# Expert rows gathered as U-V pairs of 8 KB, and coefficients made one place at a time

## The chip, the cores and the metric

One NeuronCore of one Trainium2 chip runs the whole program in a single launch. The metric is the device time of that core in microseconds (us). Lower is better. All data are float32.

## The reference, cut to what matters

Two token sets go through two layers: 128 context tokens and 512 latent tokens, each of width 1024. A layer mixes tokens (gated linear attention beside Fourier mixing) and then mixes channels with a PEER block, which is what the change touches:

```python
qry = (x @ w_query).reshape(n, 8, 2, 128)            # 8 heads, 2 half keys
s   = einsum('nhpd,hpkd->nhpk', qry, sub_keys)       # scores against 2 x 128 sub keys
# top 16 of each half, top 16 of their sums -> idx (n, 8, 16), w = softmax(top_s)
a    = gelu(einsum('nd,nhkd->nhk', xb, expert_u[ib]))  # one U row per choice
coef = w * a
out  = einsum('nhk,nhkd->nd', coef, expert_v[ib])      # one V row per choice
```

So each token chooses 8 x 16 = 128 experts of 16384 and needs, for each, one row of expert_u and one of expert_v, 4 KB each. A tile of 128 tokens has 128 "places"; in a place, each of its 128 tokens (one a partition) works on one of its choices. The context is 1 tile, the latents are 4 tiles: 128 and 512 places in each of 2 layers, 1280 places in all, each with 1 MB of rows (512 KB of U, 512 KB of V).

## The kernel before, in words

The order of the work on each engine is fixed when the program is built. Each part of the work (a Python generator) yields planned times, and `weave` merges the parts of an engine by those times; an engine then runs its list strictly in order, with semaphore waits in it. Planned times order, they do not delay. `weave` pairs the parts like this: the token mixer of the latents runs beside the PEER block of the context in both layers (`mix(l, LAT)` with `context_sums(l)`), and the latents' PEER block of layer 0 beside the token mixer of the context of layer 1 (`latent_sums(0)` with `mix(1, CTX)`). The latents' PEER block of layer 1 has nearly nothing beside it.

POOL (GpSimd) issues all gathers, in `gather(l, s)`: for place p an indirect DMA brings 128 U rows (512 KB) into one of a ring of buffers (line 709), and in the same step another brings the V rows of place p - 8 (line 716; `LAG` = 8). The U ring has 4 buffers for the context and 6 for the latents, the V ring 4 for both. A gather is held until the buffer's last reader is done: `s_dot` for U, `s_pv` for V.

VectorE (DVE) does `dot`: the row of U times the token's x, summed to one number, `araw` (line 1698). ScalarE (ACT) takes the GELU of four places at once (`gelu`, groups of `GS` = 4), DVE multiplies by the softmax weights (`coefficients`, line 1704).

- Context: DVE also adds coefficient times V row to `acc` (line 1747), in `context_sums`, for place p - 8 right after the dot of place p. The planned spacing of places is `CTX_PLACE` = 4.4 us in layer 0 and 6.0 us in layer 1, up to the planned time `CTX_BEND` = 480, and 2.3 us after it (about 64 places in layer 0, 53 in layer 1). The stage after the bend is the one in which the mixer of the latents merges its branches (eight steps z, planned 20 us apart; line 744 for the products on TensorE, lines 1590 and 1592 for DVE's part). TensorE may begin step z + 1 only when DVE has merged step z - 1.
- Latents: ACT writes four diagonal matrices at once (`diag`, two such groups in turn), and TensorE (PE) multiplies each with the V rows and sums over the 128 places of the tile in one accumulator (`latent_sums`, line 744). The order on PE puts group n of four places at the planned time of place 4n + 4 plus 8 us; places are planned 2.6 us apart.

While the latents' sums run, DVE also chooses the experts of the next heads (`choose`, in units of 64 places, the first two of 32), and POOL may gather a place only when the unit that holds it has been chosen.

SyncE loads weights through four 8 KB slots a partition; a matrix row of those is 8 KB or 4 KB a partition.

Of the kernel before, what the change touches and what calls it, by code (L numbers as in the profile page):

```python
# [28 lines left out]
P = 128  # L29
# [24 lines left out]
WIDE, NARROW = 4, 4  # L54
NWIDE = WIDE * TOPK
# [8 lines left out]
GS = 4  # L64
U_RING, V_RING = (4, 6), (4, 4)
LAG = 2 * GS
# [17 lines left out]
SLOTS = 4  # L84
# [118 lines left out]
def lat_place(p):  # L203
    return LAT_AT + LAT_PLACE * p
# [24 lines left out]
def exp_group(u):  # L229

    first, pace = unit_piece(u)
    return -int(-(first + pace * PIECES[UNITS[LAT][u][2]][1] - 6.0) // GS) + 1


EXP_AFTER = {exp_group(u): u for u in range(1, len(UNITS[LAT]))}


def lat_added(n):
    return lat_place(GS * n + GS) + 8.0
# [23 lines left out]
def laid_out(inputs):  # L263
# [32 lines left out]
    for name in ("w_af", "w_ab", "state_gla", "expert_u", "expert_v"):  # L296
        out[name] = f[name]
    out["consts"], out["fourier"] = constants()
# [3 lines left out]
def build(nc, x_prompt, x_sample, vectors, w_mod_first, w_mod_turned, cond_rows, w_qk, w_v, w_r, w_lr, w_u, w_zg, w_zf, w_gla_out, w_four_out, w_out,  # L302
          w_query, sub_keys, w_af, w_ab, state_gla, expert_u, expert_v, consts, fourier, y_prompt, y_sample, new_state):

    u_rows = expert_u.rearrange("l e d -> (l e) d")
    v_rows = expert_v.rearrange("l e d -> (l e) d")
# [28 lines left out]
    araw = [place(f"araw{i}", [P, GS]) for i in range(3)]  # L335
    gel = [place(f"gel{i}", [P, GS]) for i in range(3)]
    coef = [place(f"coef{i}", [P, GS]) for i in range(3)]
# [80 lines left out]
    peer[CTX].u = [place(f"ubuf{i}_ctx", [P, D], at=e) for i in range(U_RING[CTX])]  # L418
    peer[CTX].v = [place(f"vbuf{i}_ctx", [P, D], at=e) for i in range(V_RING[CTX])]
# [29 lines left out]
    xnat0 = place("xnat0", [P, KC, P], at=e)  # L449
    peer[LAT].u = [place(f"ubuf{i}_lat", [P, D], at=e) for i in range(U_RING[LAT])]  # L450
    peer[LAT].v = [place(f"vbuf{i}_lat", [P, D], at=e) for i in range(V_RING[LAT])]
    diag = [place(f"diag{i}", [P, GS, P], at=e) for i in range(2)]
# [14 lines left out]
    with ExitStack() as ctx:  # L467
# [30 lines left out]
        s_gu = [[sem(f"u_rows{i}_of{s}_gathered") for i in range(U_RING[s])] for s in range(2)]  # L498
        s_gv = [[sem(f"v_rows{i}_of{s}_gathered") for i in range(V_RING[s])] for s in range(2)]
# [31 lines left out]
        s_dot, s_gel, s_coef, s_diag = sem("dots_done"), sem("gelu_done"), sem("coef_ready"), sem("diagonals_ready")  # L531
# [43 lines left out]
        def place_of(l, s):  # L575
            return (l * (NT[0] + NT[1]) + s * NT[0]) * PICKS

        def ring_no(l, s, p):
            return l * NT[s] * PICKS + p
# [95 lines left out]
        def _(pool):  # L675
# [16 lines left out]
            def gather(l, s):  # L692

                p_end, lag = NT[s] * PICKS, LAG
                ring_u, ring_v, index = U_RING[s], V_RING[s], peer[s].idx
                for p in range(p_end + lag):
                    if p < p_end:
                        n = ring_no(l, s, p)
                        if s == LAT and p in UNIT_AT[s]:
                            hold(pool, s_idx, unit_no(l, s) + UNIT_AT[s][p] + 1)  # L700
                        if (l, s) == (0, LAT) and p in LATE_KEYS_AT:
                            if LATE_KEYS_AT[p] == 0:
                                hold(pool, s_x1[CTX], 2 * KC)
                            load_keys(1, CTX, [LATE_KEYS_AT[p]] if LATE_KEYS_AT[p] else [0, 1])
                        if s == LAT and p in KEYS_AT:
                            load_keys(l, s, [KEYS_AT[p]])
                        if p >= ring_u:
                            hold(pool, s_dot, place_of(l, s) + p - ring_u + 1)
                        pool.indirect_dma_start(peer[s].u[n % ring_u][:, :], None, u_rows, bass.IndirectOffsetOnAxis(  # L709
                            ap=index[:, p // PICKS, p % PICKS:p % PICKS + 1], axis=0)).then_inc(s_gu[s][n % ring_u], 16)  # L710
                    p -= lag
                    if p >= 0:
                        n = ring_no(l, s, p)
                        if p >= ring_v:
                            hold(pool, s_pv[s], n - ring_v + 1)
                        pool.indirect_dma_start(peer[s].v[n % ring_v][:, :], None, v_rows, bass.IndirectOffsetOnAxis(  # L716
                            ap=index[:, p // PICKS, p % PICKS:p % PICKS + 1], axis=0)).then_inc(s_gv[s][n % ring_v], 16)

            for l in range(DEPTH):
# [5 lines left out]
                gather(l, CTX)  # L725
# [12 lines left out]
                gather(l, LAT)  # L738
# [3 lines left out]
        def _(pe):  # L742
# [329 lines left out]
            def latent_sums(l):  # L1072
                s, p1 = LAT, peer[LAT]
                groups = NT[s] * PICKS // GS
                per_tile = PICKS // GS
                for n in range(groups):
                    yield lat_added(n)
                    t = n // per_tile
                    if n == 0:
                        pe.wait_ge(s_x1[LAT], (l + 1) * KC)  # L1080
                    if n % per_tile == 0 and t >= 1:
                        pe.wait_ge(s_on2, tile_no(l, s, t))
                    pe.wait_ge(s_diag, l * groups + n + 1)
                    for j in range(GS):
                        p = n * GS + j
                        r = ring_no(l, s, p)
                        pe.wait_ge(s_gv[s][r % V_RING[s]], gathered(V_RING[s], r))
                        for q in range(2):
                            last = mm(pair[1][:, q * 512:(q + 1) * 512], diag[n % 2][:, j, :],
                                      p1.v[r % V_RING[s]][:, q * 512:(q + 1) * 512], p % PICKS == 0, p % PICKS == PICKS - 1)  # L1090
                        last.then_inc(s_pv[s], 1)
                    if n % per_tile in (0, 4) and t >= 1:
                        half = n % per_tile // 4
                        if half:
                            pe.wait_ge(s_xu[s], 2 * tile_no(l, s, t - 1) + 1)
                        else:
                            need(pe, s_xu[s], 2 * tile_no(l, s, t - 1))
                        turn_out(l, s, t - 1, half, out_nat[t - 1])
                for half in range(2):
                    yield lat_added(groups) + 4.0 * half  # L1100
# [25 lines left out]
        def _(act):  # L1126
# [159 lines left out]
            def gelu(l, s, n):  # L1286
                act.wait_ge(s_dot, place_of(l, s) + (n + 1) * GS)
                af(gel[n % 3][:, :], araw[n % 3][:, :], ACT.Gelu_apprx_tanh).then_inc(s_gel, 1)
# [548 lines left out]
```

## Time and profile before

| | |
|---|---|
| Time, median of 3 runs | 4938.96 us (4937.1 to 4948.52) |
| Profiled execution: its span, first to last instruction | 4933.1 us |
| Profiled execution: its own time | the page gives only its span; the median stands 5.9 us above it |
| Mean granted TensorE clock | 0.947 |
| PE busy | 3932.0 us (80%) |
| DVE busy | 3078.9 us (62%) |
| ACT busy | 1199.2 us (24%) |
| POOL busy | 2831.9 us (57%) |
| DMA | 1585.40 MB, mean 321 GB/s |
| Chain that ended last | PE 20%, DMA 18%, issue 5%, POOL 3% (the chain is followed back only through the later part of the span) |

Busy time counts an engine's own instructions; for POOL an indirect DMA counts while its descriptors are made, and not while the data move. "DMA share" in a stretch is the mean busy share of the 16 DMA engines. The stages, in us from the span's start: the context's sums of layer 0 from 427 to 922 (the bend at about 695), the latents' sums of layer 0 from 1090 to 2690, the context's sums of layer 1 from 2698 to 3273 (the bend at about 3090), the latents' sums of layer 1 from 3455 to 4905.

### The profile page before, as it was taken

To read this page: it belongs to the slowest core of one execution; us is meant where nothing else is said; L and a number is where in the kernel's file an instruction comes from. 1 tells how busy PE (TensorE), PEld (TensorE's weight loads), DVE (VectorE), ACT (ScalarE), POOL (GpSimd) and SP (SyncE) were. 2 spreads that over 40 slices of the span, in tenths; PEclk is the share of its full clock that TensorE was granted. 3 is DMA by queue.
4 is the path that set the end of the run, shared out by engine and by line. 5 is a ranking of instruction groups with operands and counts; after the bars stand their busy time and mean duration, and the time that the engine had idled before them with its cause. 6 is when DMAs were issued, how large, how long until landed. Compare 5 with 4: busy or idle time off the path is not lost.

```text
span 4933.1 us, 40947 instructions
## 1 busy us (share of the span) xinstructions
PE 3932.0 (80%) x11544; PEld 1863.3 (38%) x11544; DVE 3078.9 (62%) x6951; ACT 1199.2 (24%) x2524; POOL 2831.9 (57%) x2642
## 2 busy tenths in 40 slices
PE   5798889889777777788776787999787777777776
PEld 3674444334333333344342454444332222222222
DVE  8637898775556556555655777852557566566653
ACT  2433333211223222232111343231112111111111
POOL 0001556317677677777766444630767777777775
PEclk8798889999999999999999898999999999999999
DMA  8653889758999999999988766962889999999997
GB/s 306 230 180 144 295 312 389 272 199 318 345 365 358 356 379 379 379 400 400 380 327 336 254 230 238 369 242 79 313 333 379 367 384 383 370 398 383 389 392 299
DMA packets 425891, 1585.40 MB, mean 321 GB/s; under 512 B 47680, under 2 KB 55360, under 8 KB 408640
## 3 DMA queue, kind: packets, MB, share of 16 engines
q0 software_dynamic: 376800, 1394.77, 74.8%
q1 hardware_dynamic: 44256, 183.81, 10.0%
q10 hardware_dynamic: 4608, 4.20, 0.3%
q8 instruction: 92, 1.51, 0.1%
q14 instruction: 135, 1.11, 0.1%
HBM read 1577.87 MB, written 4.72 MB: 321 GB/s over the span
## 4 chain that ended last, share of the span: by engine, by line
PE 20%; DMA 18%; issue 5%; POOL 3%; DVE 2%; ACT 1%; DVEq 1%; ACTq 0%; POOLq 0%
PE pair L744 19%; DMA vbuf_lat<-in_expert_v,idx_lat 17%; POOL ubuf_lat L709 2%; POOL vbuf_lat L716 1%; DVE acc L1747 0%; PE pair L880 0%; PE pair L885 0%; DMA ubuf_ctx<-in_expert_u,idx_ctx 0%; DVE ubuf_ctx L1698 0%; DMA ubuf_lat<-in_expert_u,idx_lat 0%; ACT L1128 0%; DVEq L1569 0%; DVE hist_lat L1566 0%; DVEq L1741 0%; ACT on_lat L1128 0%
## 5 line engine op out<-in xcount | busy, mean ns | idle before, releaser
L744 PE MATMUL pair<-vbuf_lat,diag 128*128 128x512 f32 x4096 | 2036.2, 629 | 706.6 <-DMA vbuf_lat<-in_expert_v,idx_lat 674.6
L744 PEld LDWEIGHTS pair<-vbuf_lat,diag 128*128 128x128 f32 x4096 | 731.8, 195 | 1946.4 <-DMA vbuf_lat<-in_expert_v,idx_lat 1042.3
L716 POOL DMA_INDIRECT vbuf_lat<-in_expert_v,idx_lat x1024 | 1133.9, 1107 | 464.8 <-issue 220.1
L1698 DVE CUSTOM_DVE_ANT_0 ubuf_lat<-hT,ubuf_lat 128x1024 f32<-128x1024 f32 x768 | 936.1, 1224 | 702.2 <-DMA ubuf_lat<-in_expert_u,idx_lat 698.1
L709 POOL DMA_INDIRECT ubuf_lat<-in_expert_u,idx_lat x1024 | 1089.9, 1064 | 376.8 <-issue 226.2
L744 PE MATMUL pair<-hT,slot 128*128 128x512 f32 (+1 forms) x2048 | 578.3, 442 | 24.4 <-DVE hT L1428 15.9
L1128 ACT ACTIVATE diag<-cst,coef 128x128 f32<-128x128 f32 x1024 | 326.6, 390 | 1004.4 <-DVE coef L1704 1000.4
L709 POOL DMA_INDIRECT ubuf_ctx<-in_expert_u,idx_ctx x256 | 292.3, 1142 | 482.7 <-DVE araw L1698 307.3
L1698 DVE CUSTOM_DVE_ANT_0 ubuf_lat<-xnat,ubuf_lat 128x1024 f32<-128x1024 f32 x256 | 312.0, 1224 | 250.4 <-DMA ubuf_lat<-in_expert_u,idx_lat 248.3
L744 PEld LDWEIGHTS pair<-hT,slot 128*128 128x128 f32 x2048 | 319.2, 196 | 275.4 <-issue 262.4
L1128 ACT ACT_TABLE_LOAD x318 | 408.0, 1283 | 31.9 <-DVE mT_lat L1592 15.2
L744 PE MATMUL pair<-hT,wraw 128*128 128x128 f32 (+1 forms) x1280 | 358.5, 437 | 5.6 <-ACT fourT_lat L1128 4.4
L1747 DVE SCALAR_TENSOR_TENSOR acc<-vbuf_ctx,coef,acc 128x1024 f32<-128x1024 f32 x254 | 326.3, 1284 | 47.1 <-DMA vbuf_ctx<-in_expert_v,idx_ctx 26.8
L716 POOL DMA_INDIRECT vbuf_ctx<-in_expert_v,idx_ctx x256 | 272.8, 1065 | 123.4 <-issue 73.3
L1698 DVE CUSTOM_DVE_ANT_0 ubuf_ctx<-hT,ubuf_ctx 128x1024 f32<-128x1024 f32 x256 | 311.8, 1220 | 31.7 <-DMA ubuf_ctx<-in_expert_u,idx_ctx 27.1
L1128 ACT ACTIVATE gel<-araw 128x4 f32<-128x4 f32 x320 | 65.0, 204 | 1011.4 <-DVE araw L1698 983.0
L744 PEld LDWEIGHTS pair<-hT,wraw 128*128 128x128 f32 x1280 | 199.2, 194 | 167.7 <-issue 159.2
L744 PE MATMUL pair<-slot,hT 128*128 128x256 f32 x640 | 149.8, 396 | 0.0
L744 PEld LDWEIGHTS pair<-slot,hT 128*128 128x128 f32 x640 | 125.6, 198 | 25.0 <-issue 6.5
L744 PE MATMUL pair<-mT_lat,wraw 128*128 128x512 f32 x256 | 112.3, 601 | 18.2 <-DVE mT_lat L1592 18.2
L690 POOL DMA_DIRECT2D skT_lat<-in_sub_keys x16 | 9.2, 575 | 196.8 <-DVE xT L1596 122.8
L682 POOL DMA_DIRECT2D modw<-in_w_mod_turned x28 | 14.8, 531 | 182.6 <-DVE modT L1446 182.6
(313 smaller groups left out, 3148.7 us busy)
## 6 DMA issues: line engine op xcount, KB each, us to landing
slot<-in_w_query SPq DMA_DIRECT2D x32, 1024.0 KB, 5.6
modw<-in_w_mod_turned POOLq DMA_DIRECT2D x28, 1024.0 KB, 5.7
slot<-in_w_qk SPq DMA_DIRECT2D x16, 1024.0 KB, 6.8
slot<-in_w_v SPq DMA_DIRECT2D x16, 1024.0 KB, 5.9
slot<-in_w_r SPq DMA_DIRECT2D x16, 1024.0 KB, 7.9
wraw<-in_w_zg SPq DMA_DIRECT2D x32, 512.0 KB, 6.5
wraw<-in_w_zf SPq DMA_DIRECT2D x32, 512.0 KB, 6.5
wraw<-in_w_gla_out SPq DMA_DIRECT2D x32, 512.0 KB, 6.5
```

Source lines behind the costliest of these rows:

```text
L682: pool.dma_start(buffers[m % MOD_RING][:, :, :], w_mod_turned[l, j]).then_inc(s_modw[m % MOD_RING], 16)
L690: pool.dma_start((context_area(l) if s == CTX else peer[s]).skT[h % 2][:, :, :], sub_keys[l, h]).then_inc(s_skey[h % 2], 16)
L709: pool.indirect_dma_start(peer[s].u[n % ring_u][:, :], None, u_rows, bass.IndirectOffsetOnAxis(ap=index[:, p // PICKS, p % PICKS:p % PICKS ...
L716: pool.indirect_dma_start(peer[s].v[n % ring_v][:, :], None, v_rows, bass.IndirectOffsetOnAxis(ap=index[:, p // PICKS, p % PICKS:p % PICKS ...
L744: return pe.matmul(out, lhsT, rhs, start=first, stop=last)
L1128: return nc.scalar.activation(out, in_, fn, **kw)
L1698: v.tensor_tensor_reduce(rows_of, x, rows_of, 1.0, 0.0, ALU.mult, ALU.add, araw[n % 3][:, p % GS:p % GS + 1]).then_inc(s_dot, 1)
L1747: last = stt(acc[:, :], row, coef[n % 3][:, j:j + 1], acc[:, :], ALU.mult, ALU.add)
```

## The change

The host lays U and V rows of an expert side by side, one row of 8 KB, and one indirect DMA a place brings both into a pair buffer. The rings are replaced: four pair buffers for the context; for the latents six in layer 0, and in layer 1 seven from the start and eleven from place 64 on, the last four of them in the weight slots, which by then are free (POOL waits for that once). A fixed plan (`pair_plan`) says which buffer a place takes and which place frees it. A pair is free when its V half has been used, so the U half is held as long.

In the context, V rows are added two places behind the dots (`LAG` = 2, before 8). ACT now makes coefficients place by place: GELU of one column, a drain, and a copy scaled by the weight; `coefficients` on DVE and the semaphore between them go away. For the latents ACT then writes one diagonal, of two in turn (before two groups of four), and TensorE's place is planned 3 us after the dot's (before 10.6 to 18.4 us after it). The semaphore of the dots is split in one for the context and one for the latents. Two tiles (`xnat0`, `diag`) move to other addresses.

```diff
-GS = 4
-U_RING, V_RING = (4, 6), (4, 4)
-LAG = 2 * GS
+CTX_PAIRS = 4
+PAIRS = 6
+JOINED = ((), ((0, 1), (64, SLOTS)))
+DIAGS = 2
+ARAWS = 8
+LAG = 2
...
+def lat_added(p):
+    return lat_place(p) + 3.0
+
+def pair_plan(l):
+    free, before, plan = [(n, None) for n in range(PAIRS)], PAIRS, []
+    for p in range(NT[LAT] * PICKS):
+        for at, more in JOINED[l]:
+            if p == at:
+                free = [(before + n, None) for n in range(more)] + free
+                before += more
+        buffer, freed_by = free.pop(0)
+        free.append((buffer, p))
+        plan.append((buffer, freed_by))
+    return plan
...
+    out["expert_uv"] = np.concatenate([f["expert_u"], f["expert_v"]], 2)
...
+            def gather_context(l):
+                for p in range(PICKS):
+                    n = place_of(l, CTX) + p
+                    if p >= CTX_PAIRS:
+                        hold(pool, s_pv[CTX], n - CTX_PAIRS + 1)
+                    pool.indirect_dma_start(uv_ctx[n % CTX_PAIRS][:, :, :].rearrange("p a d -> p (a d)"), None, uv_rows, ...)
...
+            def gather_latents(l):
+                for p in range(NT[LAT] * PICKS):
+                    if p in UNIT_AT[LAT]:
+                        hold(pool, s_idx, unit_no(l, LAT) + UNIT_AT[LAT][p] + 1)
...
+                    if (p, SLOTS) in JOINED[l]:
+                        hold(pool, s_qm, 2 * (2 * l + LAT + 1) * PH)
+                    buffer, freed_by = PAIR_PLAN[l][p]
+                    if freed_by is not None:
+                        hold(pool, s_pv[LAT], place_of(l, LAT) + freed_by + 1)
+                    pool.indirect_dma_start(uv[buffer][:, :, :].rearrange("p a d -> p (a d)"), None, uv_rows, ...)
...
+            def coefficient(l, s, p):
+                c = slice(p % ARAWS, p % ARAWS + 1)
+                act.wait_ge(s_dot[s], place_of(l, s) + p + 1)
+                af(gel[s][:, c], araw[s][:, c], ACT.Gelu_apprx_tanh)
+                act.drain()
+                return af(coef[s][:, c], gel[s][:, c], ACT.Copy, scale=peer[s].wts[:, p // PICKS, p % PICKS:p % PICKS + 1])
...
                 for p in range(places):     # ACT, latents
+                    yield lat_place(p) + 1.4
...
+                    coefficient(l, s, p)
...
+                    act.drain()
+                    if p >= DIAGS:
+                        act.wait_ge(s_pv[s], p0 + p - DIAGS + 1)
+                    af(diag[p % DIAGS][:, :], ident, ACT.Copy, scale=coef[s][:, c:c + 1]).then_inc(s_diag, 1)
...
                     q = p - LAG             # DVE, context
                     if q >= 0:
+                        c = coef[s][:, q % ARAWS:q % ARAWS + 1]
                         dve.drain()
+                        dve.wait_ge(s_coef, place_of(l, s) + q + 1)
+                        row = uv_ctx[(place_of(l, s) + q) % CTX_PAIRS][:, 1, :]
...
+                    dve.wait_ge(s_guv[buffer], PAIR_LANDED[l][p])     # DVE, latents
+                    if p >= ARAWS:
+                        dve.wait_ge(s_diag, place_of(l, s) + p - ARAWS + 1)
```

## Rows read from the trace of the kernel before

**Rows 1.** The page, busy time, share of the span, instructions.
```profile
PE 3932.0 (80%) x11544; PEld 1863.3 (38%) x11544; DVE 3078.9 (62%) x6951; ACT 1199.2 (24%) x2524; POOL 2831.9 (57%) x2642
```
**Rows 2.** Busy time (x instructions) by stretch: PE, PEld, DVE, ACT, POOL, clock, DMA share, GB/s.
```profile
427.00:695.00 268.00, 220.64 (x779) 123.68 (x777) 215.87 (x309) 93.89 (x132) 133.53 (x120) 0.88 0.75 266
695.00:905.00 210.00, 203.04 (x485) 94.23 (x486) 174.94 (x233) 65.96 (x96) 142.45 (x132) 0.98 1.00 400
...
1500.00:2500.00 1000.00, 783.24 (x2508) 379.98 (x2509) 568.82 (x1494) 264.49 (x631) 727.09 (x662) 0.97 0.98 380
...
3090.00:3273.00 183.00, 180.07 (x429) 81.23 (x428) 149.05 (x197) 58.80 (x83) 116.97 (x108) 1.00 0.95 378
...
3455.00:3660.00 205.00, 168.19 (x436) 75.51 (x435) 107.70 (x290) 39.09 (x100) 138.74 (x126) 0.96 0.86 311
3660.00:4905.00 1245.00, 913.21 (x1867) 319.86 (x1866) 740.30 (x1866) 196.54 (x605) 949.50 (x903) 0.99 0.99 381
```
**Rows 3.** POOL's groups, 3660 to 4905: count, busy us, mean ns, idle before.
```profile
L716 POOL DMA_INDIRECT vbuf_lat<-in_expert_v,idx_lat x456 | 501.6, 1100 | 152.1 <-issue 87.1 <-PE pair L744 64.7 <-DVE araw L1698 0.3
L709 POOL DMA_INDIRECT ubuf_lat<-in_expert_u,idx_lat x447 | 448.7, 1004 | 138.4 <-issue 87.1 <-PE pair L744 51.2
```
**Rows 4.** POOL's instructions in order of time, near 4816.
```profile
4815.41 0.94 POOL L716 DMA_INDIRECT vbuf_lat<-in_expert_v,idx_lat  x1 [0.31 <-issue]
4816.66 1.01 POOL L709 DMA_INDIRECT ubuf_lat<-in_expert_u,idx_lat  x1 [0.30 <-PE pair L744]
4817.98 0.94 POOL L716 DMA_INDIRECT vbuf_lat<-in_expert_v,idx_lat  x1 [0.30 <-issue]
```
**Rows 5.** DMA view of 4750 to 4850, where only 4 KB rows move.
```profile
DMA packets 11233, 40.93 MB, mean 409 GB/s; under 512 B 1247, under 2 KB 1247, under 8 KB 11230
...
q0 software_dynamic: 11230, 40.90, 102.4%
```
**Rows 6.** DMA view of 1015 to 1020, where mostly 8 KB rows move.
```profile
DMA packets 320, 2.11 MB, mean 422 GB/s; under 512 B 45, under 2 KB 45, under 8 KB 80
...
q0 software_dynamic: 320, 2.11, 103.0%
```
**Rows 7.** POOL's groups, 1500 to 2500, one of two.
```profile
L716 POOL DMA_INDIRECT vbuf_lat<-in_expert_v,idx_lat x328 | 355.7, 1084 | 160.2 <-issue 78.6 <-PE pair L744 61.3 <-DVE araw L1698 20.2
```
**Rows 8.** DVE's groups for the context, 695 to 905.
```profile
L1747 DVE SCALAR_TENSOR_TENSOR acc<-vbuf_ctx,coef,acc 128x1024 f32<-128x1024 f32 x66 | 84.8, 1285 | 14.5 <-DMA vbuf_ctx<-in_expert_v,idx_ctx 9.6 <-issue 0.4
L1698 DVE CUSTOM_DVE_ANT_0 ubuf_ctx<-hT,ubuf_ctx 128x1024 f32<-128x1024 f32 x66 | 80.5, 1220 | 6.9 <-DMA ubuf_ctx<-in_expert_u,idx_ctx 6.9
```
**Rows 9.** The dots of the context: group of 3090 to 3273, and first and last start.
```profile
L1698 DVE CUSTOM_DVE_ANT_0 ubuf_ctx<-hT,ubuf_ctx 128x1024 f32<-128x1024 f32 x53 | 64.6, 1220 | 4.2 <-DMA ubuf_ctx<-in_expert_u,idx_ctx 4.1
...
L1698 DVE CUSTOM_DVE_ANT_0 ubuf_ctx<-hT,ubuf_ctx x256: 1160/1219/1242, 442.2 to 3255.9; 128x1024 f32<-128x1024 f32 x128
```
**Rows 10.** Plain loads of two sizes, KB each, median us to landing (3405 to 3411, 3310 to 3328).
```profile
slot<-in_w_query SPq DMA_DIRECT2D x1, 1024.0 KB, 4.7
...
wraw<-in_w_out SPq DMA_DIRECT2D x3, 512.0 KB, 3.5
```
**Rows 11.** Landing of the context's V gathers: 440 to 560, 695 to 905, whole span.
```profile
DMA to landing us min/median/max: 4.9/6.3/10.6
...
DMA to landing us min/median/max: 5.3/8.6/12.5
...
DMA to landing us min/median/max: 4.2/7.1/12.5
```
**Rows 12.** ACT's instructions by tile, 1500 to 2500: duration ns min/median/max.
```profile
L1128 ACT ACTIVATE diag<-cst,coef x328: 384/387/405, 1500.6 to 2497.3; 128x128 f32<-128x128 f32 x164
L1128 ACT ACTIVATE gel<-araw x81: 187/205/206, 1502.9 to 2482.5; 128x4 f32<-128x4 f32 x81
L1128 ACT ACT_TABLE_LOAD  x78: 1283/1283/1283, 1520.1 to 2424.5; - x78
```
**Rows 13.** ACT's waits for PE, 1500 to 2500: total us, times, longest us.
```profile
ACT sg_ctx L1128 <- PE pair L744: 48.3, 8, 8.2
...
ACT on_ctx L1128 <- PE pair L885: 35.6, 4, 14.2
```

More of the change, by code:

```diff
@@ L82 @@
 C_W = 2432
-SLOTS = 4
 WCOLS = 256
@@ L226, in unit_piece, with exp_place, pair_landings @@
     return start + 1.5, (length - 4) / PIECES[UNITS[LAT][u][2]][0]
-def exp_group(u):
+def exp_place(u):
     first, pace = unit_piece(u)
[L232 to L239, printed above, removed]
+    return -int(-(first + pace * PIECES[UNITS[LAT][u][2]][1]) // 1) + 1
+EXP_AFTER = {exp_place(u): u for u in range(1, len(UNITS[LAT]))}
+def lat_added(p):
[11 more added lines that the diff above has]
+    return plan
+PAIR_PLAN = [pair_plan(l) for l in range(DEPTH)]
+def pair_landings():
+    landed, values = {}, []
+    for plan in PAIR_PLAN:
+        values.append([])
+        for buffer, _ in plan:
+            landed[buffer] = landed.get(buffer, 0) + 16
+            values[-1].append(landed[buffer])
+    return values
+PAIR_LANDED = pair_landings()
 def ctx_place(l, p):
@@ L448, in build @@
     peer[LAT].idx = place("idx_lat", [P, NT[LAT], PICKS], U32, at=e)
[L449 to L452, printed above, removed]
+    uv = [place(f"uvbuf{i}", [P, 2, D], at=e) for i in range(PAIRS)]
+    diag_at = [zone + 24576]
+    diag = [place(f"diag{i}", [P, P], at=diag_at) for i in range(DIAGS)]
+    assert diag_at[0] <= area[CTX].end
+    uv.append(place("uvbuf_low", [P, 2, D], at=q))
+    xnat0 = place("xnat0", [P, KC, P], at=[zone + 20480])
+    assert q[0] <= zone + 20480
+    uv += [place(f"uvbuf_slot{i}", [P, 2, D], at=[slots_at + i * SLOT]) for i in range(SLOTS)]
     assert e[0] <= end, (e[0], end)
@@ L1072, in latent_sums @@
             def latent_sums(l):
[L1073 to L1079, printed above, removed]
+                s, p0, places = LAT, place_of(l, LAT), NT[LAT] * PICKS
+                for p in range(places):
+                    yield lat_added(p)
+                    t = p // PICKS
+                    if p == 0:
                         pe.wait_ge(s_x1[LAT], (l + 1) * KC)
-                    if n % per_tile == 0 and t >= 1:
+                    if p % PICKS == 0 and t >= 1:
                         pe.wait_ge(s_on2, tile_no(l, s, t))
[L1083 to L1093, printed above, removed]
+                    buffer, _ = PAIR_PLAN[l][p]
+                    pe.wait_ge(s_guv[buffer], PAIR_LANDED[l][p])
+                    pe.wait_ge(s_diag, p0 + p + 1)
+                    for q in range(2):
+                        last = mm(pair[1][:, q * 512:(q + 1) * 512], diag[p % DIAGS][:, :],
+                                  uv[buffer][:, 1, q * 512:(q + 1) * 512], p % PICKS == 0, p % PICKS == PICKS - 1)
+                    last.then_inc(s_pv[s], 1)
+                    if p % PICKS in (3, 19) and t >= 1:
+                        half = p % PICKS // 16
                         if half:
```

152 lines of the change are left out of this document (53 added, 99 removed).

## The prediction

> **What bounds the kernel now.** I read the busy time by stretch first, cut at the stages of the sums, since the page's shares mix them: POOL's 57% [rows 1] is an average over stages in which it does nothing and stages in which it never stops.
>
> In the latents' sums of layer 1 after the first 64 places (3660 to 4905) PE is busy 913 us of 1245 and DVE 740 us, and the DMA share is 0.99 [rows 2]. POOL shows 950 us there, yet its 903 gathers are each preceded by a gap: 152.1 + 138.4 us of idle beside 501.6 + 448.7 us of work [rows 3], 1241 us of 1245 in all. The gap is 0.30 us each time [rows 4], whoever is named for it. So POOL never waits: 903 gathers are 451.5 places, 2.76 us a place, which is two gathers of 1.10 and 1.00 us and two gaps. In the quietest piece the spacing from one V gather to the next is 4817.98 - 4815.41 = 2.57 us [rows 4], and there the DMA moves 409 GB/s at a share of 102% [rows 5]: 1.049 MB a place at 409 GB/s is 2.56 us. The two limits lie close: DMA at 2.56, POOL somewhat above it on average.
>
> In the latents' sums of layer 0 (1500 to 2500) 328 places take 1000 us [rows 7], 3.05 us each, with a DMA share of 0.98 and 380 GB/s [rows 2]. The places' own rows are 344 MB of the 380; 36 MB are weights. POOL's 662 instructions with their gaps of 0.30 make 727 + 199 = 926 us. Here DMA and POOL both run near full, with small stalls.
>
> In the context's sums after the bend (695 to 905, and 3090 to 3273) PE is busy 203 of 210 and 180 of 183 us [rows 2]: the mixer's products are the bound. DVE is close behind, 175 of 210 us, of which the context takes 84.8 + 80.5 [rows 8].
>
> **The change, part by part.**
>
> *POOL.* One gather a place for two: 1280 instructions fewer. Alone with its gap a gather costs 1.24 to 1.40 us [rows 3, 4], below the 2.5 us that the data need, so POOL drops out. Its instruction still writes 128 rows; a price for rows of 8 KB isn't shown. Bounds: as now (1.0 us), or twice (2.0 us, still under 2.5 with the gap). I take as now; either is hidden.
>
> *The packets.* With 8 KB rows the DMA moved 422 GB/s at a share of 103% [rows 6], with 4 KB rows 409 at 102% [rows 5]: a place falls from 2.56 to 1.049/0.422 = 2.48 us. The Trainium skill, "DMA: Bandwidth & Descriptors", section "SWDGE vs HWDGE vs iDMA", gives a packet as at most 4096 bytes preferably; by that rule the long rows would be cut and nothing of the 0.08 us would come. Rows 6 speak against it: 240 of their 320 packets are 8 KB or more.
>
> *Latents, layer 1.* The first 64 places (3455 to 3660, DMA share 0.86 [rows 2]) stand beside the query products; I leave them. For the other 448, eleven buffers allow 8 MB and more on the way, so I expect the DMA's own pace, 2.48, and 0.03 for the ends of units, where POOL must wait for the choice: 448 x (2.76 - 2.51) = 112 us gained. Ends: 0.12 a place (54) if the small stalls stay, 0.28 (125) if none does.
>
> *Latents, layer 0.* The floor is 2.48 us of rows plus 36 MB of weights over 328 places at 409 GB/s, 0.27 us: 2.75 against 3.05. Over 384 places that is 115 us. But six pairs give less room than it seems: a pair is held from its gather to its product, at least 4.2 + 1.2 (landing; see below), 1.3 (dot), about 1.0 (ACT) and 2.0 (PE), plus 0.3, some 10 us, of the 6 x 2.48 = 14.9 that the ring gives. That leaves 4.9 us for lateness of DVE, ACT or PE alike; today a V buffer has 4 x 2.56 = 10.2 against 4.2 + 2.0 + 0.3, 3.7 us, but for PE's lateness alone. I take 60% of the floor's gain, 70 us. Ends: all of it (115), or a loss of 20 (the rival on ACT).
>
> *ACT.* A place costs GELU 0.2, scaled copy about 0.2 (priced like the GELU), diagonal 0.39 [rows 12] and two drains, some 1.0 us; ACT is busy 264 of 1000 us now [rows 2], so it has room. GELU every place instead of every fourth means more switches with the mixer's Exp. A table load is 1.28 us and there were 78 in 1000 us [rows 12], at most two for each group of 81; in the context's stages the GELU comes four times as often between the steps of the mixer, whose chain runs through ACT. I put 10 us a layer there, between 0 and 50 (40 loads of 1.28). Behind ACT's new wait for the dot of each place stand the mixer's copies and Exps, for which PE and DVE wait, and behind its wait for PE two places back the next GELU; both are short while all engines keep to the plan. The Trainium skill, "ScalarE: Activation LUTs", section "What ACT_TABLE_LOAD costs", has 1283 ns for the load, as the trace, and 2.66 us for a whole switch with its drain, which no row here shows apart; by it those 10 us would be 21.
>
> *The context's loop.* This is the price of the change. Gather p + 4 may start when the V rows of place p are added, which now happens after the dot of place p + 2; it must land before the dot of place p + 4. Two spacings of places are therefore no less than one dot and addition, (84.8 + 80.5)/66 = 2.50 us [rows 8], plus the way L from release to landing. With t the spacing: 2t >= 2.5 + L. Before, eight halves and eight places of lag let the DVE run at 2.5 us. L is not in the trace. From below: the shortest half, 4.2 [rows 11], plus 1.2 for the doubled bytes (4.7 against 3.5 us for plain loads of 1024 and 512 KB [rows 10]), plus 0.3: 5.7. From above: the median after the bend, 8.6 [rows 11], plus 1.2 and 0.3: 10.1. But 8.6 arises with up to eight halves on the way; now at most two or three pairs are, and DVE idles while POOL issues. The nearer row is the early stage's median of 6.3 [rows 11], in which a V half already stands behind its U half. I take L = 6.3, t = 4.4.
>
> After the bend a place takes 210/66 = 3.18 us in layer 0 [rows 2, 8] and (3255.9 - 3090)/53 = 3.13 in layer 1 [rows 9]. 64 x (4.4 - 3.18) = 78 and 53 x (4.4 - 3.13) = 67 us more. PE is nearly full there and may run only one merge step ahead of DVE, so all but that slack (about 17 us, of the plan) reaches the end, twice: 145 - 34 = 111. Before the bend layer 0 is planned at 4.4, just what the loop can do: 0 here, and 64 us for each us that t is above. Layer 1 is planned at 6.0 and has room.
>
> *At nothing.* DVE loses the `coefficients` (0.16 us in four places); the waits on `s_diag` eight places back lie behind six or more buffers; moved tiles cost nothing.
>
> **The sum.** -112 - 70 + 111 + 20 = -51 us on the profiled execution of 4933 (span), and the median of the runs is 5.9 us above that span: 4939 - 51 = 4888.
>
> **The rivals.**
> 1. *The context's loop is slower and decides (slower).* The change's loss in the context is 181t - 665 (64 + 53 places after the bend, 64 before it; 78 + 67 - 34 + 20 = 131 at 4.4); it reaches the 182 us gained at t = 4.68, L = 6.9, only 0.6 us above my value. With L = 7.4 (a quarter of the way to the loaded end) t = 4.95 and the loss is 231: 4939 - 182 + 231 = 4988. For it: landings have medians of 7.1 over the span [rows 11], and DVE has other work and PE waits in its list. Against it: with fewer bytes on the way they should shorten.
> 2. *Both good ends.* L = 5.7, t = 4.1: 59 + 51 - 14 = 96; latents -125 and -115: 4795. For it: POOL and DMA were full [rows 3, 5].
> 3. *ACT starves PE in layer 0.* ACT waits for PE within the mixer up to 14.2 us [rows 13]; today eight diagonals cover that, then two (5 us). Layer 0 gains nothing and loses 20: 4888 + 90 = 4978. Against it: ACT arrives early because it runs ahead of PE, and then no longer can.
> 4. *8 KB rows move as two packets* (the change doesn't do what it says): a place then costs what it does in rows 5 without one of the two sets of small packets, some 2.55 us, so 832 x 0.07 = 58 us of the gain are missing: 4946. Against it rows 6.
>
> **How the numbers follow.** Forecast 4888, chance 0.48, own range 4840 to 4935. Rival 1: 0.22, rival 2: 0.15, rival 3: 0.10, rival 4: 0.05. What a measurement can tell from no change is 0.3%, 15 us. Faster: 0.41 of the forecast's, 0.15 of rival 2, 0.01 each of rivals 3 and 4: 0.58. Same: 0.04 + 0.01 + 0.01 + 0.03 = 0.09. Slower: 0.03 + 0.21 + 0.08 + 0.01 = 0.33. The range goes from rival 2 to just over rival 1, 4790 to 5010.
>
> **What would show it.** POOL's instructions near 1360 and its busy time halved; a spacing of gathers near 2.5 us and over 410 GB/s in layer 1 after place 64; in the context after the bend DVE waiting 1.5 to 2 us for each pair and places 4.4 us apart, with PE waiting for the merges, which it doesn't now; landings of pairs near 6 us there. I am wrong if PE stays full after the bend (the loop is hidden), if landings stay over 7 us (rival 1), if PE waits for `diag` by more than 50 us in layer 0 (rival 3), or if the pace of layer 1 stays at 2.56 or more.

## The result and the profile after

The changed kernel takes 4997.43 us (median of 4 runs, 4989.69 to 5006.92), the kernel before on the same chip 4943.74 (4 runs): ratio 1.0097, 95% interval 1.0074 to 1.0119. It is slower by 1%, where the forecast was 4888 and faster. The time is that of rival 1, the context's loop (4988). The profiled executions have spans of 5005.1 and 4933.1 us, 72 us apart where the medians are 54 apart: the profiled execution of the changed kernel is the slowest of its four, so the stretches below may overstate the loss by some 18 us in all.

From the page of the changed kernel: the busy line that answers to [rows 1], the granted TensorE clock in 40 equal slices of the span (tenths of full speed), and two groups of the context.

```profile
span 5005.1 us, 44176 instructions
PE 3936.2 (79%) x11544; PEld 1893.1 (38%) x11544; DVE 3071.5 (61%) x6631; ACT 1850.9 (37%) x4776; POOL 1638.3 (33%) x1362
PEclk8898778779999899989999889888999999999999
L731 POOL DMA_INDIRECT uvbuf_ctx<-in_expert_uv,idx_ctx x256 | 257.4, 1005 | 1202.9 <-DVE acc L1769 998.8
L1726 DVE CUSTOM_DVE_ANT_0 uvbuf_ctx<-hT,uvbuf_ctx 128x1024 f32<-128x1024 f32 x256 | 313.3, 1224 | 418.5 <-DMA uvbuf_ctx<-in_expert_uv,idx_ctx 415.6
```

PE and DVE are busy for the same time; POOL has 1280 instructions fewer and ACT 650 us more. The last two lines are the finding in short: POOL sat 1203 us idle ahead of the context's gathers, 999 of them until an addition had freed a pair, and DVE 416 us ahead of the dots until the pair had landed.

Where the 72 us come from is read off the starts of the dots, which mark the stages (before, after, and the experiment `halves` of the next section; us; the last row makes each column up to its span):

| stretch | before | after | after - before | halves |
|---|---|---|---|---|
| context 0: first dot to dot 64 (the bend) | 263.8 | 326.6 | +62.8 | 271.5 |
| context 0: dot 64 to last | 198.2 | 313.4 | +115.2 | 204.6 |
| latents 0: first to last dot | 1578.4 | 1480.8 | -97.6 | 1483.1 |
| context 1: first dot to dot 75 (the bend) | 383.5 | 432.7 | +49.2 | 397.8 |
| context 1: dot 75 to last | 166.5 | 257.5 | +91.0 | 171.1 |
| latents 1: first to last dot | 1428.5 | 1313.5 | -115.0 | 1312.5 |
| all that lies between and around | 914.1 | 880.6 | -33.5 | 880.2 |

The context's loop loses 318 us, the latents gain 213 and the joints between stages 33. The latents' last dots stand nearer to what follows (45.3 us from the last dot to the end before, 29.9 after; 33.4 to the context's first dot of layer 1 before, 18.8 after). That the dots no longer run ahead of the V rows is the likely reason; no run isolates it.

By stretch, columns as in [rows 2]; the four rows are context 0 before and after the bend, latents 0, latents 1.

```profile
439.00:765.00 326.00, 232.99 (x781) 135.35 (x781) 229.48 (x306) 128.91 (x254) 61.14 (x61) 0.79 0.66 233
765.00:1079.00 314.00, 206.70 (x445) 88.96 (x443) 169.78 (x209) 85.25 (x190) 63.27 (x63) 0.83 0.70 251
1640.00:2750.00 1110.00, 916.72 (x2872) 451.67 (x2871) 688.47 (x1771) 492.50 (x1392) 456.54 (x390) 0.94 0.98 396
3850.00:4950.00 1100.00, 851.01 (x1781) 304.42 (x1780) 711.97 (x1721) 419.62 (x1344) 645.17 (x438) 0.99 1.01 417
```

After the bend PE is busy 206.7 us, much as before (203.0 in [rows 2]), but in 314 us instead of 210: two thirds busy where it was full, and at a granted clock of 0.83 where it had 0.98. The DMA moves 251 GB/s where it moved 400. No engine is busy for the whole of this stretch, so it is a loop of waits. The waits of 765 to 1079 (total us, times, longest):

```profile
POOL uvbuf_ctx L731 <- DVE acc L1769: 233.3, 59, 9.3
...
DVE uvbuf_ctx L1726 <- DMA uvbuf_ctx<-in_expert_uv,idx_ctx: 137.8, 54, 6.1
PE pair L778 <- DVE mT_lat L1623: 73.7, 5, 17.8
```

It runs POOL, DMA, DVE, POOL, and PE waits 73.7 us outside of it, in five steps of the merge. One turn, first on DVE, then on POOL, in order of time:

```profile
882.68 1.22 DVE L1726 CUSTOM_DVE_ANT_0 uvbuf_ctx<-hT,uvbuf_ctx 128x1024 f32<-128x1024 f32 x1 [3.80 <-DMA uvbuf_ctx<-in_expert_uv,idx_ctx]
...
884.00 1.28 DVE L1769 SCALAR_TENSOR_TENSOR acc<-uvbuf_ctx,coef_ctx,acc 128x1024 f32<-128x1024 f32 x1
887.51 1.22 DVE L1726 CUSTOM_DVE_ANT_0 uvbuf_ctx<-hT,uvbuf_ctx 128x1024 f32<-128x1024 f32 x1 [2.22 <-DMA uvbuf_ctx<-in_expert_uv,idx_ctx]
...
892.26 1.23 DVE L1726 CUSTOM_DVE_ANT_0 uvbuf_ctx<-hT,uvbuf_ctx 128x1024 f32<-128x1024 f32 x1 [2.14 <-DMA uvbuf_ctx<-in_expert_uv,idx_ctx]
```
```profile
886.10 0.94 POOL L731 DMA_INDIRECT uvbuf_ctx<-in_expert_uv,idx_ctx  x1 [5.47 <-DVE acc L1769]
890.93 0.94 POOL L731 DMA_INDIRECT uvbuf_ctx<-in_expert_uv,idx_ctx  x1 [3.90 <-DVE acc L1769]
```

The addition ends at 884.00 + 1.28 = 885.28, POOL's gather starts at 886.10 (0.82 later), and the dot that needs those rows starts at 892.26: L = 6.98 us. Two places are 892.26 - 882.68 = 9.58 us = 2.60 of DVE's work + 6.98, so a place is 4.79. Over all 117 places after the two bends, counted from the trace, DVE's part (start of the dot to end of the addition) is 2.61 us and L is 7.34 in the mean, 6.88 in the median. (2.61 + 7.34)/2 = 4.98 us a place, and the dots stand 4.98 us apart in layer 0 (313.5 us over 63 spans) and 4.95 in layer 1 (257.5 over 52). The prediction's law 2t = 2.5 + L holds; its L was 6.3.

The landings of the pairs, from issue, 765 to 1079, 3201 to 3459 and the whole span; they answer to [rows 11]:

```profile
DMA to landing us min/median/max: 5.4/5.8/9.4
...
DMA to landing us min/median/max: 5.3/6.0/8.4
...
DMA to landing us min/median/max: 5.3/5.7/18.5
```

And the latents. The DMA view of 4700 to 4800, answering to [rows 5]:

```profile
DMA packets 5786, 42.13 MB, mean 421 GB/s; under 512 B 645, under 2 KB 645, under 8 KB 645
...
q0 software_dynamic: 5782, 42.08, 101.2%
```

8 KB rows move at 421 GB/s where 4 KB rows moved at 409, in half the packets (5786 for 11233). A place now takes 2.527 us in layer 1 after place 64, before 2.742.

### The profile page after: what moved, and what is told of

Same layout as the page of the kernel before. It is cut to its first block, busy times and chain, and to the rows that moved or that the text cites. A ratio compares the mean times of both kernels' runs of the same rounds, so it can differ in the third digit from the quotient of the medians.

```text
span 5005.1 us, 44176 instructions
## 1 busy us (share of the span) xinstructions
PE 3936.2 (79%) x11544; PEld 1893.1 (38%) x11544; DVE 3071.5 (61%) x6631; ACT 1850.9 (37%) x4776; POOL 1638.3 (33%) x1362
## 4 chain that ended last, share of the span: by engine, by line
DMA 34%; PE 24%; DVE 13%; issue 9%; POOL 6%; ACT 5%; DVEq 2%; ACTq 1%; POOLq 0%
PE pair L778 23%; DMA uvbuf<-in_expert_uv,idx_lat 16%; DMA uvbuf_ctx<-in_expert_uv,idx_ctx 12%; DMA uvbuf_slot<-in_expert_uv,idx_lat 4%; POOL uvbuf L750 4%; DVE acc L1769 3%; DVE uvbuf_ctx L1726 3%; ACT L1158 2%; POOL uvbuf_slot L750 2%; DVE uvbuf L1726 1%; DMA uvbuf_low<-in_expert_uv,idx_lat 1%; ACT diag L1158 1%; DVEq L1763 1%; PE pair L914 1%; ACT coef_lat L1158 1%
## 5 line engine op out<-in xcount | busy, mean ns | idle before, releaser
L778 PE MATMUL pair<-uvbuf,diag 128*128 128x512 f32 x3240 | 1583.7, 626 | 387.9 <-ACT diag L1158 386.4
L750 POOL DMA_INDIRECT uvbuf<-in_expert_uv,idx_lat x810 | 1029.9, 1271 | 1195.1 <-PE pair L778 897.2
L1726 DVE CUSTOM_DVE_ANT_0 uvbuf<-hT,uvbuf 128x1024 f32<-128x1024 f32 x593 | 725.7, 1225 | 587.8 <-DMA uvbuf<-in_expert_uv,idx_lat 575.8
L778 PEld LDWEIGHTS pair<-uvbuf,diag 128*128 128x128 f32 x3240 | 595.8, 197 | 1285.7 <-issue 1273.6
L1726 DVE CUSTOM_DVE_ANT_0 uvbuf_ctx<-hT,uvbuf_ctx 128x1024 f32<-128x1024 f32 x256 | 313.3, 1224 | 418.5 <-DMA uvbuf_ctx<-in_expert_uv,idx_ctx 415.6
L1158 ACT ACTIVATE diag<-cst,coef_lat 128x128 f32<-128x128 f32 x1024 | 411.1, 401 | 306.1 <-PE pair L778 245.4
L778 PE MATMUL pair<-uvbuf_slot,diag 128*128 128x512 f32 x656 | 320.9, 615 | 92.8 <-ACT diag L1158 92.4
L1726 DVE CUSTOM_DVE_ANT_0 uvbuf<-xnat,uvbuf 128x1024 f32<-128x1024 f32 x217 | 265.3, 1224 | 200.7 <-DMA uvbuf<-in_expert_uv,idx_lat 199.0
L1769 DVE SCALAR_TENSOR_TENSOR acc<-uvbuf_ctx,coef_ctx,acc 128x1024 f32<-128x1024 f32 x254 | 326.3, 1285 | 28.1 <-ACT coef_ctx L1158 4.4
L1158 ACT ACTIVATE coef_lat<-gel_lat,wts_lat 128x1 f32<-128x1 f32 x1024 | 301.4, 294 | 72.8 <-issue 3.1
```

What stands on the lines that cost most here:

```text
L750: pool.indirect_dma_start(uv[buffer][:, :, :].rearrange("p a d -> p (a d)"), None, uv_rows, bass.IndirectOffsetOnAxis(ap=peer[LAT].idx[:, ...
L778: return pe.matmul(out, lhsT, rhs, start=first, stop=last)
L1158: return nc.scalar.activation(out, in_, fn, **kw)
L1726: v.tensor_tensor_reduce(rows_of, x, rows_of, 1.0, 0.0, ALU.mult, ALU.add, result).then_inc(done, 1)
L1769: last = stt(acc[:, :], row, c, acc[:, :], ALU.mult, ALU.add)
```

## The experiments

Theory A: the context's loop of four pairs, two places behind, costs the time, by t = (2.5 + L)/(4 - lag). Theory B: the loss comes from ACT, which now has one GELU, one scaled copy and more table loads per place of the context. Later runs ask what each part of the gain in the latents needs.

**lag1 and lag3: the additions one or three places behind.**

```
-LAG = 2
+LAG = 1        (lag3: LAG = 3)
```

> The changed kernel with the context's sums one place behind the dots, not two. Theory A (the loop of the four pair buffers sets the context's pace: release to landing L, about 6.9 us as the changed kernel's trace shows, plus one dot and addition, 2.5 us, must fit in 4 - LAG places): the bound falls from (2.5 + 6.9)/2 = 4.7 to (2.5 + 6.9)/3 = 3.1 us a place, about what TensorE's products allow after the bend. Total about 4997 - 240 = 4760, DVE's waits for uvbuf_ctx fall from 416 us to under 100. Theory B (the coefficients made place by place on ACT, with the GELU's table loads, are what delays the context): one place less of room makes it slower, 5050 or more, with DVE waiting for coef_ctx.

> The changed kernel with the context's sums three places behind. Theory A: one place must hold the whole loop, 2.5 + 6.9 = 9.4 us a place instead of 4.9 after the bend and 5.1 to 5.8 before it: 256 places x about 4.2 us more, total about 6070, landing unchanged near 5.7. Theory B (ACT's coefficients late): more room, so the same or faster, 4950 to 5000.

Measured: lag1 4836.39 us (4830 to 4842), ratio 0.9764, interval 0.9721 to 0.9807; lag3 6006.59 us in a single run. One number takes 161 us away or puts 1009 on. Lag3's dots stand 9.19 and 9.17 us apart after the bend; with one pair less to work ahead, each place waits for a whole turn. Its dots:

```profile
L1726 DVE CUSTOM_DVE_ANT_0 uvbuf_ctx<-hT,uvbuf_ctx x256: 1214/1225/1227, 440.0 to 4460.2; 128x1024 f32<-128x1024 f32 x128
...
  DMA uvbuf_ctx<-in_expert_uv,idx_ctx: 1460.9, 246
```

Of 256 dots 246 waited for the DMA, 1461 us in all. B expected lag3 no slower, so B falls as the main cause. A's 6070 came out within 63 us. But lag1 missed A's 4760 by 76 us: after the bend it takes 3.87 and 3.99 us a place where the law gives (2.5 + 6.9)/3 = 3.13. Two things are behind it. The first: L is not a constant. The landings of the pairs after the bend of layer 0, of lag3 (1013 to 1592) and of lag1 (734 to 977):

```profile
DMA to landing us min/median/max: 5.3/5.6/8.4
...
DMA to landing us min/median/max: 5.5/6.6/9.8
```

Counted over both bends, a landing takes 5.7 us in the mean with one pair free to move (lag3), 6.4 with two (the changed kernel) and 7.3 with three (lag1). L from release to dot is 6.56, 7.34 and 8.93, the last with 0.6 us in which the pair had landed and DVE was at other work. The law with its own L gives 2.61 + 6.56 = 9.17 for lag3, as measured, and (2.61 + 8.93)/3 = 3.85 for lag1. That more pairs share the DMA (136 GB/s in that stretch of lag3, 251 in the changed kernel, 320 in lag1) is the likely reason for the longer landings; no run isolates it. The second is ACT. DVE's waits over lag1's whole span:

```profile
DVE acc L1769 <- ACT coef_ctx L1158: 124.0, 28, 13.3
...
DVE uvbuf_ctx L1726 <- DMA uvbuf_ctx<-in_expert_uv,idx_ctx: 121.0, 82, 9.7
```

One place behind, DVE stands up to 13.3 us until ACT, busy with the mixer, has the coefficient, and the pair's release is late with it. After the bends these waits are 47 us of the 450, 0.4 us a place or about 0.14 of the pace; the longer L is the larger part. Two places behind, ACT's lateness is covered (4.4 us of such waits in the whole changed kernel), and the cover costs a pair.

**addfirst: two places behind, but the addition ahead of the dot.**

```
 for p in range(places):
+    add place p - LAG (and free its pair)
     dot of place p
-    add place p - LAG (and free its pair)
```

> The changed kernel with DVE adding the V rows of place p - 2 ahead of the dot of place p, not behind it. Theory A: the pair is released one dot (1.25 us) earlier in the loop, 2t = 1.25 + 6.9, t = 4.1 instead of 4.7; over 256 places at most 0.6 us each: about 4997 - 120 = 4880. Theory B: nothing to gain, 4990 or more.

Measured: 4847.62 us (a single run), 3.95 and 3.98 us a place after the bend. The order alone gives the loop a third place of room, and 150 us. A was nearer (4880), B (4990 or more) is out, but A's expression was wrong: the pair of place p - 1 is now freed right behind the dot of place p and takes the rows of place p + 3, so a turn still holds one dot and one addition and spans three places, 3t = 2.5 + L. L is longer here too, 8.76 in the mean, and DVE waits for ACT, 99.6 us over the span, so both three-place forms end at the same pace of 3.9 to 4.0.

**halves: the context as it was, the latents changed.** U and V rows of the context are gathered apart into 4 + 4 halves, the additions eight places behind; the latents keep their pairs and ACT its coefficients place by place.

```
-ARAWS = 8
-LAG = 2
+ARAWS = 16
+LAG = 8
...
-    hold(pool, s_pv[CTX], n - CTX_PAIRS + 1)
-    pool.indirect_dma_start(uv_ctx[...], None, uv_rows, ...)
+    hold(pool, s_dot[CTX], n - CTX_PAIRS + 1)
+    pool.indirect_dma_start(u_ctx[...], None, half_rows[0], ...)
+    (and for q = p - LAG)
+    hold(pool, s_pv[CTX], n - CTX_PAIRS + 1)
+    pool.indirect_dma_start(v_ctx[...], None, half_rows[1], ...)
```

> The changed kernel with the context's rows gathered as in the kernel before: U rows of 4 KB and V rows of 4 KB in rings of four, sums eight places behind; coefficients still place by place on ACT; latents unchanged (pairs). Theory A: the context's four stages run as before (the changed kernel lost 62, 115, 48 and 91 us in them) and the latents keep what they gained (98 and 115 us): 4944 - 213 = 4731, within 30. Theory B (ACT's coefficients): the loss stays, 4950 to 5000.

Measured: 4722.31 us, ratio 0.9533 (0.9491 to 0.9576). A is met within 9 us, and the whole gain of the latents stays (the table above). Against the kernel before, the context here loses 33 us in the two layers together (476.1 against 462.0, and 568.9 against 550.0 us), and what differs there is in the main ACT's work (DVE has the `coefficients` less). Part of it may be table loads. ACT's groups of them over the whole span, in the kernel before, in `halves` and in `h_group` of the next experiment:

```profile
L1128 ACT ACT_TABLE_LOAD x318 | 408.0, 1283 | 31.9 <-DVE mT_lat L1592 15.2
...
L1168 ACT ACT_TABLE_LOAD x330 | 423.4, 1283 | 30.7 <-DVE araw_lat L1736 13.4
...
L1168 ACT ACT_TABLE_LOAD x320 | 410.6, 1283 | 32.3 <-DVE araw_lat L1743 13.4
```

Between the first and the last dot of the context, both layers, they are 122, 130 and 120. A GELU at every place makes few switches more than one at every fourth: 8 loads, 10 us of ACT's time, against 33 us lost.

**h_group: halves, with the context's GELU over four places again.**

```
-for p in range(PICKS):
-    coefficient(l, CTX, p).then_inc(s_coef, 1)
+for p in range(3, PICKS, 4):
+    one GELU over the four columns up to p, a drain, four scaled copies
+    last.then_inc(s_coef, 4)
```

> The kernel halves with the context's GELU taken over four places at once on ACT, as before, and four scaled copies behind it. If the 15 us a layer that the context's stages still lose against the kernel before come from the GELU of each place among the mixer's functions (table loads and waits), they come back: 4722 - 25 = 4697. If they come from something else (order of the context's sums, copies on ACT): within 8 us of 4722.

Measured: 4705.95 us, ratio 0.9488 (0.9446 to 0.9529). Timed again on one chip in five rounds each, as h_group5 and halves5:

> The kernel h_group again, beside halves on one chip. If grouping the context's GELU is worth what one look at each showed (16 us): 4706, 0.3% below halves in the same rounds. If that was chance between chips: within 5 us of halves.

> The kernel halves again, beside h_group on one chip. 4722 us, ratio to the kernel before 0.953.

Measured: 4709.22 us, ratio 0.9504 (0.9484 to 0.9524), against 4719.18, ratio 0.9524 (0.9504 to 0.9544). The profiles are 16 us apart each time (4704.7 and 4720.8; 4699.2 and 4715.1), the medians 10, and the intervals overlap: the sign is likely, the size of 16 not confirmed by the medians. In the profiles the gain lies in the context's four stretches, which take 17 and 16 us longer than before with the GELU grouped and 33 and 33 without. So ACT's work by place costs the context some 33 us, about half of which comes back by grouping, together with 10 table loads (13 us of ACT's time). Whether it comes back through the loads or through the fewer instructions is open, and so is the other half.

**h_split: halves, but each pair of the latents by two gathers of 4 KB rows.** Theory P: POOL's two gathers a place were the limit of before. K: the rate at which 4 KB rows move (2.56 us a place) was. B: neither, what gained is the form of the ring, and the pairs keep it.

```
-pool.indirect_dma_start(uv[buffer][...], None, uv_rows, ...).then_inc(s_guv[buffer], 16)
+for i in range(2):
+    pool.indirect_dma_start(uv[buffer][:, i, :], None, half_rows[i], ...).then_inc(s_guv[buffer], 16)
```

> The kernel halves (context gathered as before, 4722 us) with each pair of the latents filled by two gathers of 4 KB rows, U then V, issued together; same buffers, same plan. Theory P (what the latents gained is POOL's time: before, two gathers and two gaps, 2.7 us a place): layer 1 after place 64 goes back from 2.53 to about 2.74 us a place with POOL never waiting, layer 0 gives back most of its 95 us: 4722 + 95 + 60 = 4877. Theory K (only the packets matter): 2.48 becomes 2.56, 960 places x 0.06: 4780. Theory B (the buffers matter): 4722 to 4740.

Measured: 4903.98 us, ratio 0.9884 (0.9838 to 0.9929). The gain in the steady pace is gone: 2.732 us a place in layer 1 after place 64 (before 2.742), 3.074 in layer 0 after place 128 (before 3.049). Of the 211 us that `halves` gains in the latents' two stretches 176 are lost; the rest lies in the first places of each layer. Its window 3800 to 4800, columns as in [rows 2], and under it two of POOL's six groups there, columns as in [rows 3]:

```profile
3800.00:4800.00 1000.00, 723.30 (x1490) 256.08 (x1488) 597.62 (x1408) 348.49 (x1120) 775.56 (x735) 0.99 1.00 385
```
```profile
L761 POOL DMA_INDIRECT uvbuf<-in_expert_u,idx_lat x199 | 219.9, 1105 | 61.5 <-issue 57.6 <-PE pair L789 2.7 <-DVE wts_lat L1731 1.1
...
L761 POOL DMA_INDIRECT uvbuf<-in_expert_v,idx_lat x200 | 202.2, 1011 | 60.9 <-issue 60.6 <-PE pair L789 0.3
```

POOL's 735 gathers with their gaps fill the thousand us (778 of work, 225 of gap) and it hardly waits for anyone; the DMA share says 1.00 too, but at 385 GB/s, where 4 KB rows can do 409 [rows 5]. The share is full in both, the rate is not: in layer 1 POOL is the bound, and P holds there. Taking 2.56 as what 4 KB rows would allow, 2.74 - 2.56 = 0.18 of the 0.21 us that a place of layer 1 gained was POOL's; that is a sum, no run shows it alone. K alone is refuted by its number (4780); the remaining 0.03, the longer rows, matters only once POOL is out of the way. In layer 0 POOL does wait in h_split (160 us for PE in 1565), so there the parts of POOL and of the DMA are not separated.

**h_six: halves, with six pairs in layer 1 as in layer 0, instead of up to eleven.**

```
-JOINED = ((), ((0, 1), (64, SLOTS)))
+JOINED = ((), ())
```

> The kernel halves with six pair buffers in layer 1 too (JOINED empty), instead of seven and eleven. Theory B (room for lateness gave layer 1 its gain): the loss is in layer 1 alone, 50 to 100 us, 4770 to 4820. Theory P: a pair is held some 10 us of the 14.9 that six buffers give, so within 15 us of 4722.

Measured: 4729.13 us, ratio 0.9539 (0.9497 to 0.9582); 2.534 us a place. The extra pairs bring 0.007 us a place. Six are enough in layer 1 to keep the DMA full.

**h_pool: halves, with three memsets of 128x256, each behind a drain, after every gather of the latents in layer 1.** Meant to find how much POOL can carry before it binds again.

```
+if l == 1:
+    for i in range(3):
+        pool.drain()
+        pool.memset(idle_tile[:, :], 0.0)
```

> The kernel halves with three small drained memsets of a spare tile on POOL behind each gather of the latents in layer 1, about 1 us of POOL's time a place; rows of 8 KB, buffers and plan stay. If POOL's time a place was what held 2.74 us a place in the kernel before (and in h_split), the pace of layer 1 follows POOL's sum here too: once gather, gap and memsets pass 2.5 us a place the pace rises with them, POOL never waits, and the DMA stays below 417 GB/s with long rows. With 2.8 us of POOL a place: 4722 + 448 x 0.3 = 4850. If instead the 4 KB rows were the limit, the pace stays at 2.53 and the time at 4722, and POOL's gathers only shorten (1.46 us now, 0.94 at least).

Measured: 7163.86 us (a single run). The cost was far mis-sized: the drain behind a gather waits nearly 5 us, so POOL takes 7.3 us a place, and the run says nothing on how much POOL can carry. So that POOL bounded the kernel before rests on POOL's full time in [rows 3] and in h_split alone. Around 4300, in order of time:

```profile
4300.46 1.17 POOL L766 MEMSET idle_tile<- 128x256 f32 x3 [4.90 <-issue]
4302.09 0.94 POOL L761 DMA_INDIRECT uvbuf<-in_expert_uv,idx_lat  x1 [0.47 <-issue]
```

It served for two things, the drain and gathers that stand alone (last section).

## Why the prediction was wrong

**The step that failed is "The context's loop".** Its mechanism was right and its size was not: the prediction had 111 us for it, and the measured cost is 318 - 33 = 285 (318 in the context's four stretches, less the 33 that `halves` shows with the old gathers). Three terms were off.

- *L was 6.3, measured 7.34 in the mean, so t was 4.4, measured 4.98 and 4.95.* Over half of it was the hand-over: from the end of an addition to the start of POOL's gather 0.81 us in the median and 0.88 in the mean, where I had put 0.3, the gap between gathers of a POOL that never stops [rows 4]. A POOL that waits on a semaphore starts later here than one that is kept busy. The landing was sized right in its median (5.8 and 6.0 from issue; I had asked for near 6), but the pace goes by the mean, 6.4, and the slow landings (up to 9.6 us) make that 0.4 longer. The merges that DVE has between the places add little, since a dot starts 0.1 us behind its landing in the mean. The prediction set the turning point at L = 6.9 itself. The two stretches after the bend lost 206 us where the prediction had 78 + 67 = 145: 61 us.
- *The slack of one merge step, 34 us, did not exist.* The last dot of layer 0 is 175 us late and the first dot of the latents behind it as well (1268.8 against 1094.1). DVE's lateness passed through whole.
- *The early stage was charged at 0 and cost 112.* I compared the loop's t with the planned spacing, 4.4 and 6.0 us a place. Planned times order and do not delay, and in the kernel before the dots in fact stood 4.12 and 5.11 us apart in the mean (263.8/64 and 383.5/75). In layer 0 that alone makes a turn of 9.4 us, 4.7 a place (2.61 of work, 0.81 of hand-over and a mean landing of 5.98 in that stage) cost 37 us. And places come unevenly: a loop that holds one turn per two places binds where two places lie close. In the kernel before, 78% of the two-place spans in layer 0 and 61% in layer 1 are shorter than 9.4 us. The sum of what each lacks to 9.4, halved, is 69 and 57 us; +63 and +49 were measured, the part of ACT in them. The sum is an estimate, since a lateness can also be made up in a later gap. For lag3, with one-place spans and 9 us a turn, the same count gives 346 and 365 against 309 and 312 measured. A planned 6.0 hid this.

**ACT.** Charged 20 us in the two contexts, `halves` shows 33. Table loads rose by 12 over the whole span (15 us of ACT's time), 8 of them between the context's dots; whether the rest is the hand-overs through ACT at each place or its extra instructions was not separated.

**Latents, layer 1.** -112 predicted, -115 measured; pace 2.51 predicted, 2.527 measured.

**Latents, layer 0.** -70 predicted, -98 measured. After place 128 the pace fell from 3.049 to 2.892, about half of the way to the floor of 2.75, near the 60% assumed. The rest, 37 us, is in the first 128 places, where I had expected little.

**POOL.** Out of the way, as forecast. Its busy time fell only to 1638 us, not to half, because a gather of the latents, 1.1 us in the mean before, now took 1.2 in layer 0 and 1.5 in layer 1 (last section); with 2.5 us to spend that cost nothing.

**The rivals.** Rival 1 holds, with t = 4.97 for its 4.95 and L = 7.34 for its 7.4. Rival 2 falls with L. Rival 3 falls: layer 0 gained, and PE was not starved (917 of 1110 us busy, as against 783 of 1000). But the sign that I had set for it, over 50 us of PE's waits for `diag` in layer 0, did come, since the wait before was larger. PE's longest wait from the first to the last dot of that stage, before (1094 to 2673) and after (1269 to 2750):

```profile
PE pair L744 <- DMA vbuf_lat<-in_expert_v,idx_lat: 312.4, 275, 14.3
...
PE pair L778 <- ACT diag L1158: 244.1, 181, 9.8
```

The wait for rows became a wait for the diagonal, which is made behind the dot, which waits for the same rows; the sign could not tell the rival from the forecast. Rival 4 falls: 42 MB went in 5786 packets, of which 645 are small, and 42.08 MB / 5137 is 8.19 KB, a whole row. The rule of the Trainium skill that I had weighed, "DMA: Bandwidth & Descriptors", section "SWDGE vs HWDGE vs iDMA", of packets of at most 4096 bytes, does not describe these gathers.

The account: my terms gave -51, the span moved +72. The loop is 174 over (61 + 34 + 112, less the 33 of ACT that lie in its stretches), ACT 13 over, the latents 31 under and the joints 33 under: 174 + 13 - 31 - 33 = 123, the whole difference.

## What to carry to other kernels

When two buffers with separate lives become one, the new buffer lives as long as both, so write down the loop (release, hand-over, landing, use) and divide by the buffers that are free to move, here 4 - 2; take each term from a place where the engine waits, not from where it streams, and take means, not medians. Freeing one pair more helps less than this law says, for the landings get longer. Compare such a loop with the measured spacing of the work in windows of its length, not with the plan. Where joining helps one part (here the latents, -213 us) and hurts another, make it in that part alone: `halves` and `h_group` are 4.7 to 5.1% faster than the kernel before, the whole change 1% slower.

## What the runs showed of the hardware

**A gather that starts inside a DVE instruction with two inputs waits for its end.** In h_pool the gathers of layer 1 stand 7.3 us apart, and nothing queues up behind them. Beside MAX8, beside TENSOR_REDUCE, and beside TENSOR_TENSOR:

```profile
3903.20 0.87 DVE L1662 MAX8 top_lat<-sc_lat 128x8 f32<-128x128 f32 x4
...
3903.63 0.94 POOL L761 DMA_INDIRECT uvbuf<-in_expert_uv,idx_lat  x1 [0.47 <-issue]
...
4264.18 1.22 DVE L1724 TENSOR_REDUCE keyf_lat<-hot_lat 128x64 f32<-128x1024 f32 x1
...
4264.61 0.94 POOL L761 DMA_INDIRECT uvbuf_slot<-in_expert_uv,idx_lat  x1 [0.47 <-issue]
...
4256.45 1.22 DVE L1717 TENSOR_TENSOR hot_lat<-rank_ab_lat,cst 128x1024 f32<-128x1024 f32 x1
...
4256.88 1.61 POOL L761 DMA_INDIRECT uvbuf_slot<-in_expert_uv,idx_lat  x1 [0.47 <-issue]
...
4257.75 1.23 DVE L1721 TENSOR_TENSOR hot_lat<-hot_lat,tif_lat 128x1024 f32<-128x1024 f32 x1
```

Of 511 gathers of that stage 12 took over 1.2 us, and just these 12 started inside a TENSOR_TENSOR of 1024 columns; each ended 0.82 us behind it (above: 4256.45 + 1.22 + 0.82 = 4258.49 = 4256.88 + 1.61). It is the same with the dot, which has two inputs too. Counted from the traces: of the kernel before 452 gathers, and of the changed kernel 512, started well inside a dot (over 0.1 us behind its start, over 0.25 us ahead of its end), and every one ended 0.81 to 0.86 us behind the dot, so it took 1.06 to 1.94 us, the longer the earlier in the dot it began. A gather that started while DVE was idle took 0.93 to 0.99 us in both kernels, also where a dot began during it (502 and 204 cases). So it is the start that decides, and not the overlap. The change made more of POOL's gathers start inside a dot, 512 of 1280 for 452 of 2560, while it halved their number. The Trainium skill, "SBUF — State Buffer", section "Who interferes with whom", says that a DVE instruction with two SBUF inputs contends with a GpSimd instruction that reads SBUF, through a shared port; the traces agree where the DVE instruction came first, with 0.94 us that become 1.6 and more.

**Row length does not set a gather's time on POOL.** Alone it takes 0.94 us for 128 rows of 4 KB [rows 4] and of 8 KB.

**A drain behind an indirect gather waits until its rows have landed.** In h_pool it held POOL 4.4 to 6.7 us, 4.7 in the median, and in 502 of 512 cases the memset behind it started 0.15 us after the landing of the gather (for the one at 4302.09 above: landed at 4307.56, next memset at 4307.70).

**A full DMA share is not a full DMA.** It reads 1.00 at 385 GB/s (h_split) and 1.01 at 417 GB/s (the changed kernel). Why was not tested; only the rate tells the two apart.
